# The fourth modulation piece issued ahead of the old states' loads, tokens turned while it arrives, scale and shift split per contraction chunk over two engines

## The edit

The fourth piece, the first projection block and one more piece are now issued right after the tokens, and the 26 loads of old states behind them. The row copies of the first four pieces are split between ScalarE and VectorE (two groups each). TensorE turns the parameter rows and all tokens before it multiplies the fourth piece, into banks that the pieces leave free. The 256 prompt tokens are then scaled and shifted per chunk of 128 channels, chunks 0 to 3 by ScalarE in one activation each and chunks 4 to 7 by VectorE in one operation each, after VectorE's four operations on the sample tokens. The first projection waits chunk by chunk instead of for all of it. The old states are turned between the second and the third projection.

```diff
--- before.py
+++ after.py
@@ -291,6 +291,8 @@
         for key, banks in MG_STEPS.items():
             MG_STEPS[key] = [(mg_n + i, bk) for i, bk in enumerate(banks)]
             mg_n += len(banks)
+        X_FIRST = [(0, 0), (0, 2), (2, 0), (2, 4), (0, 4), (0, 6)]
+        X_BANK = [0, 2, 7, 3, 5, 6]
         GA_STEPS = [(kind, j) for kind in range(2) for j in range(2)]
 
         def level_half(ap, l, odd):
@@ -335,7 +337,7 @@
             return ("ada_mm", i + 1) if kind == "ada" else ("proj_mm", [4, 8, 12, 14, 17, 21, 25, 29][i])
 
         def ada_bank(n):
-            return bank[[3, 4, 6][n % 3] if n < N_ADA1 else n % 3]
+            return bank[[3, 5, 6, 1][n] if n < N_ADA1 else n % 3]
 
 
         RING_BASE = [len(range(i, N_ADA + len(RING_IN), RING)) for i in range(RING)]
@@ -559,12 +561,14 @@
                 ring_load(n)
             load(xs[:, 0:2, :], x_prompt[0].rearrange("(t p) d -> p t d", p=P), "x_in")
             load(xs[:, 2, :], x_sample.rearrange("s t d -> (s t) d"), "x_in")
+            for n in range(RING, 2 * RING):
+                ring_load(n)
             for b in range(RB):
                 load(past_r[NSEQ * b:NSEQ * (b + 1), :], state_rwkv_shift[0, :, 0, tok(b)], "past_in")
             for b in range(QB):
                 load(past_q[24 * (b % 4):24 * (b % 4 + 1), b // 4, :],
                      state_gdn_conv[0, :, :, tok(b)].rearrange("s w c -> (s w) c"), "past_in")
-            for n in range(RING, len(RING_SEQ)):
+            for n in range(2 * RING, len(RING_SEQ)):
                 ring_load(n)
 
 
@@ -753,14 +757,20 @@
                 act.wait_ge(S("ada_mm"), n + 1)
                 if n >= RING:
                     act.wait_ge(S("ada_t"), n - RING + 1)
-                for j in range(4):
+                n_rows = 2 if n < N_ADA1 else 4
+                for j in range(n_rows):
                     rows = slice(32 * j, 32 * j + 9)
                     f(mod_part[rows, n % RING, :], ada_bank(n)[rows, :], ACT.Copy,
-                      "ada_row" if j == 3 else "act_chain", hold=False)
+                      "ada_row" if j == n_rows - 1 else "act_chain", hold=False)
 
             act.wait_ge(S("pool_chain"), n_ident[0])
             for n in range(N_ADA1):
                 mod_rows(n)
+            act.wait_ge(S("mod_ev"), 1)
+            for k in range(4):
+                act.wait_ge(S("x_turned"), k // 2 + 1)
+                f(hT[:, k, 0:SEQ], bank[X_BANK[k // 2]][:, SEQ * (k % 2):SEQ * (k % 2) + SEQ], ACT.Identity, "hT_act",
+                  hold=False, scale=modT[:, 8 + k, 0:1], bias=modT[:, k, 0:1])
             load(w2a2[0:64, :], w2[0], "row_in")
             load(w2a2[64:128, :], a2[0], "row_in")
             load(g2_sb, g2[0], "row_in")
@@ -787,7 +797,7 @@
             def mg(q, key):
                 merge_gates(MG_STEPS.get((q, key), []))
 
-            act.wait_ge(S("past_ev"), 2)
+            act.wait_ge(S("start_ev"), 5)
             load(par[:, 24:40].rearrange("p (w k) -> p w k", w=2),
                  b_ada[0, 3 * D:5 * D].rearrange("(w p k) -> p w k", w=2, p=P), "par_in")
             for n in range(RB):
@@ -1022,16 +1032,21 @@
 
             dve.wait_ge(S("start_t"), 1)
             cp(cT[:, :, :], bank[1][:, 0:72].rearrange("p (k r) -> p k r", r=9), "start_ev")
-            dve.wait_ge(S("pool_chain"), n_const[0])
+            def mod_rows(n):
+
+                dve.wait_ge(S("ada_mm"), n + 1)
+                if n >= RING:
+                    dve.wait_ge(S("ada_t"), n - RING + 1)
+                for j in (2, 3):
+                    rows = slice(32 * j, 32 * j + 9)
+                    cp(mod_part[rows, n % RING, :], ada_bank(n)[rows, :], "start_ev" if j == 3 else None, hold=False)
+
+            dve.wait_ge(S("pool_chain"), n_ident[0])
+            for n in range(3):
+                mod_rows(n)
             dve.wait_ge(S("start_t"), 2)
-            cp(par[:, :], bank[0][:, 0:130], "start_ev")
-            dve.wait_ge(S("start_t"), 3)
-            cp(rwp[:, :, 1 + SEQ:].rearrange("p b (s t) -> p b s t", s=NSEQ)[:, :, :, 0],
-               bank[2][:, 0:112].rearrange("p (b s) -> p b s", s=NSEQ), "past_ev")
-            qs = qkv[:, :, 3 + SEQ:].rearrange("p b (s t) -> p b s t", s=NSEQ)
-            for w in range(3):
-                cp(qs[:, :, :, w], bank[2][:, 112:400].rearrange("p (b s w) -> p b s w", s=NSEQ, w=3)[:, :, :, w],
-                   "past_ev" if w == 2 else None)
+            cp(par[:, :], bank[1][:, 72:202], "start_ev")
+            mod_rows(3)
 
             def mod_blocks(src, b0, b1, plus_one):
                 tt(modT[:, b0:b1, :], src[:, 9 * b0:9 * b1].rearrange("p (b r) -> p b r", r=9),
@@ -1040,7 +1055,7 @@
                     ts(modT[:, b:b + 8, :], modT[:, b:b + 8, :], 1.0, None, ALU.add, name="mod_ev")
 
             dve.wait_ge(S("ada_t"), N_ADA1)
-            mod_blocks(bank[5], 0, 16, [8])
+            mod_blocks(bank[4], 0, 16, [8])
 
             def modulate(before, shift, scale, banks, tiles=range(TILES)):
 
@@ -1060,7 +1075,27 @@
                     tt(out, src, sc, ALU.mult)
                     tt(out, out, sh, ALU.add, "hT")
 
-            modulate(0, 0, 8, [0, 2, 3, 4, 6, 7])
+            for i in (2, 3):
+                k0 = X_FIRST[i][1]
+                dve.wait_ge(S("x_turned"), i + 1)
+                src, out = [v.rearrange("p k (s t) -> p k s t", s=NSEQ) for v in (
+                    bank[X_BANK[i]][:, :].rearrange("p (k t) -> p k t", k=4), hT[:, k0:k0 + 4, tok(2)])]
+                sc, sh = [modT[:, b + k0:b + k0 + 4, 1:9].unsqueeze(3).broadcast_to([P, 4, NSEQ, LS]) for b in (8, 0)]
+                tt(out, src, sc, ALU.mult)
+                tt(out, out, sh, ALU.add, "hT")
+            for k in range(4, KC):
+                dve.wait_ge(S("x_turned"), k // 2 + 3)
+                ts(hT[:, k, 0:SEQ], bank[X_BANK[k // 2 + 2]][:, SEQ * (k % 2):SEQ * (k % 2) + SEQ], modT[:, 8 + k, 0:1],
+                   modT[:, k, 0:1], ALU.mult, ALU.add, "hT", hold=False)
+
+            dve.wait_ge(S("pool_chain"), n_const[0])
+            dve.wait_ge(S("start_t"), 3)
+            cp(rwp[:, :, 1 + SEQ:].rearrange("p b (s t) -> p b s t", s=NSEQ)[:, :, :, 0],
+               bank[1][:, 72:184].rearrange("p (b s) -> p b s", s=NSEQ), "past_ev")
+            qs = qkv[:, :, 3 + SEQ:].rearrange("p b (s t) -> p b s t", s=NSEQ)
+            for w in range(3):
+                cp(qs[:, :, :, w], bank[1][:, 184:472].rearrange("p (b s w) -> p b s w", s=NSEQ, w=3)[:, :, :, w],
+                   "past_ev" if w == 2 else None)
 
 
             for b in range(RB):
@@ -1543,6 +1578,8 @@
 
             def turn_modulation(n):
                 pe.wait_ge(S("ada_row"), n + 1)
+                if n < N_ADA1:
+                    pe.wait_ge(S("start_ev"), [2, 3, 4, 6][n])
                 if 6 <= n < 10:
                     half = slice(64 * (n % 2), 64 * (n % 2) + 64)
                     for k in range(KC):
@@ -1550,35 +1587,52 @@
                         last = mm(bank[3][half, c:c + 9], mod_part[:, n % RING, k:512:KC], part_sel,
                                   start=True, stop=True)
                 for c in range(0 if 6 <= n < 10 else 4):
-                    last = mm(bank[5 if n < N_ADA1 else 3][:, 36 * n + 9 * c:36 * n + 9 * c + 9],
+                    last = mm(bank[4 if n < N_ADA1 else 3][:, 36 * n + 9 * c:36 * n + 9 * c + 9],
                               mod_part[:, n % RING, tok(c)], part_sel, start=True, stop=True)
                 sig(last, "ada_t")
 
-            for n in range(N_ADA1):
-                modulation(n, n)
-                if n:
-                    turn_modulation(n - 1)
-            turn_modulation(N_ADA1 - 1)
-            pe.wait_ge(S("pool_chain"), n_const[0])
+            def turn_first(i):
+                t0, k0 = X_FIRST[i]
+                for j in range(4):
+                    t, k = (j % 2, k0 + j // 2) if t0 == 0 else (2, k0 + j)
+                    last = tr(bank[X_BANK[i]][:, tok(j)], xs[:, t, tok(k)], ident[:, :])
+                sig(last, "x_turned")
+
+            modulation(0, 0)
+            modulation(1, 1)
+            turn_modulation(0)
+            modulation(2, 2)
+            turn_modulation(1)
             pe.wait_ge(S("par_in"), 16 * 8)
-            tr(bank[0][:, 0:110], par_a, ident[0:110, 0:110])
-            sig(tr(bank[0][:, 110:130], par_b, ident[0:20, 0:20]), "start_t")
-            pe.wait_ge(S("past_in"), 16 * (RB + QB))
-            tr(bank[2][:, 0:112], past_r, ident[0:112, 0:112])
-            for a in range(3):
-                last = tr(bank[2][:, 112 + 96 * a:112 + 96 * (a + 1)], past_q[:, a, :], ident[0:96, 0:96])
-            sig(last, "start_t")
+            tr(bank[1][:, 72:182], par_a, ident[0:110, 0:110])
+            sig(tr(bank[1][:, 182:202], par_b, ident[0:20, 0:20]), "start_t")
             pe.wait_ge(S("x_in"), 32)
-            pe.wait_ge(S("start_ev"), 2)
-            pe.wait_ge(S("past_ev"), 2)
-            turn_x([0, 2, 3, 4, 6, 7], "x_turned")
```

(29 more changed lines are left out.)

## The computation

```python
mod = jax.nn.silu(c) @ p['w_ada'] + p['b_ada']                 # c: 9 requests, w_ada: 1024 x 6144
sh1, sc1, ga1, sh2, sc2, ga2 = jnp.split(mod[:, None, :], 6, axis=-1)
h = x * (1.0 + sc1) + sh1
proj = (h @ p['w_in']).astype(jnp.float32)
ya, conv_new, gdn_new = _gdn_branch(proj, conv_buf, gdn_S, p)      # conv_buf: the last 3 q/k/v rows of before
yb, shift_new, rwkv_new = _rwkv7_branch(proj, shift_buf, rwkv_S, p)  # shift_buf: the last row of before
...
x = _layernorm(DN_ALPHA * x + (1.0 + ga1) * mix, p['ln1_g'], p['ln1_b'])
h2 = x * (1.0 + sc2) + sh2
x = _layernorm(DN_ALPHA * x + (1.0 + ga2) * _moe(h2, p), p['ln2_g'], p['ln2_b'])
```

## The kernel as it stood

| what | value |
| --- | --- |
| time, median of 3 runs (lowest to highest) | 1448.04 us (1446.37 to 1448.91) |
| profiled execution: its own time, and its span | 1446.43 us, 1444.4 us |
| TensorE busy | 1247.6 us, 86% of the span |
| VectorE, ScalarE, GpSimd busy | 484.5 us, 231.1 us, 132.7 us |
| TensorE busy in the first of 40 slices (36.1 us each), then the next seven, in tenths | 3, 6 9 9 9 9 9 9 |
| DMA engines busy in the first two slices, in tenths | 9, 5 |
| granted TensorE clock, mean | 0.907 |

### Profiler output for the unedited kernel

The page is one execution under the profiler, slowest core; times in us unless marked ns, Lnnn a source line. Parts: engine busy times, 40 slices in busy tenths (PEclk is TensorE's granted clock), DMA queues, the critical chain, the costliest instruction groups (busy, mean ns, idle before and its releaser), DMA issues. The chain is left out here.

```text
span 1444.4 us, 18560 instructions
## 1 busy us (share of the span) xinstructions
PE 1247.6 (86%) x7612; PEld 713.0 (49%) x7612; DVE 484.5 (34%) x1135; ACT 231.1 (16%) x451; POOL 132.7 (9%) x179
## 2 busy tenths in 40 slices
PE   3699999968889979978969899998888988898866
PEld 1455546547768659654446454443333443444322
DVE  0333266745445326332264122221111111211018
ACT  2021334130211110110002111111111111111000
POOL 6000000020400000000000111111111111111000
PEclk8799889967799989999979999999999999999988
DMA  9544711040250110043334688999999999999763
GB/s 307 185 175 175 279 42 58 1 93 4 59 147 3 46 48 26 1 164 133 117 124 182 258 311 343 419 424 421 412 408 415 395 399 420 391 393 392 269 268 138
DMA packets 94675, 319.31 MB, mean 221 GB/s; under 512 B 21270, under 2 KB 36202, under 8 KB 68860
## 3 DMA queue, kind: packets, MB, share of 16 engines
q1 hardware_dynamic: 80104, 290.10, 51.6%
q0 software_dynamic: 11520, 25.19, 4.5%
q10 hardware_dynamic: 2964, 2.80, 0.6%
HBM read 306.90 MB, written 27.92 MB: 232 GB/s over the span
## 5 line engine op out<-in xcount | busy, mean ns | idle before, releaser
L2136 PE MATMUL bank<-ring,MT 128*64 128x512 f32 (+1 forms) x608 | 206.0, 654 | 48.2 <-issue 48.2
L2136 PEld LDWEIGHTS bank<-ring,MT 128*64 128x64 f32 (+1 forms) x608 | 71.1, 162 | 162.7 <-issue 162.7
L1582 PE MATMUL bank<-hx,ring 128*128 128x384 f32 x416 | 145.5, 513 | 6.5 <-DVE hx L996 5.5
L1461 DVE SCALAR_TENSOR_TENSOR gate<-zs,slot_gate,bank 128x256 f32<-128x256 f32 x40 | 19.2, 480 | 325.0 <-ACT zs L966 325.0
L1582 PEld LDWEIGHTS bank<-hx,ring 128*128 128x128 f32 x416 | 83.4, 202 | 66.1 <-issue 9.7
L2136 PE MATMUL bank<-qr,MT 128*64 128x512 f32 (+1 forms) x208 | 103.6, 657 | 2.7 <-issue 2.7
L2121 PE MATMUL bank<-inv,qr 128*64 128x512 f32 (+1 forms) x304 | 94.9, 597 | 0.0
L2136 PE MATMUL bank<-hx,MT 128*128 128x512 f32 (+1 forms) x208 | 91.7, 594 | 0.0
L1705 PE MATMUL bank<-hx,ring 128*128 128x384 f32 x256 | 88.9, 506 | 0.0
L498 POOL DMA_INDIRECT MT<-h_rows,slot_ids x40 | 40.8, 1020 | 470.1 <-PE bank L2046 450.3
L2121 PE MATMUL bank<-qr 128*64 128x512 f32 (+1 forms) x208 | 73.0, 596 | 0.6 <-ACT qr L970 0.6
(11 more groups left out here) (408 smaller groups left out, 1722.5 us busy)
## 6 DMA issues: line engine op xcount, KB each, us to landing
ring<-in_we_gate_dram SPq DMA_DIRECT2D x38, 1024.0 KB, 13.2
ring<-in_we_up_dram SPq DMA_DIRECT2D x38, 1024.0 KB, 24.1
inv<-in_we_down_dram SPq DMA_DIRECT2D x38, 1024.0 KB, 22.7
qr<-in_we_down_dram SPq DMA_DIRECT2D x26, 1024.0 KB, 23.7
ring<-in_w_ada_dram SPq DMA_DIRECT2D x12, 2048.0 KB, 14.2
ring<-in_w_in_dram SPq DMA_DIRECT2D x7, 2048.0 KB, 9.1
qr<-in_we_gate_dram SPq DMA_DIRECT2D x13, 1024.0 KB, 15.4
qr<-in_we_up_dram SPq DMA_DIRECT2D x13, 1024.0 KB, 26.6
```

The costliest lines, as they stand in the source:

```text
L1461: V.scalar_tensor_tensor(out=act_t[:, j % 2, :], in0=sil[:, j % 2, :], scalar=slot_gate[:, j % 6:j % 6 + 1], in1=gu_bank(j)[:, DE:2 * DE], ...
L1582: last = mm(bank[4 + n % 4][:, 0:T], ring[:, u, k, tok(c)], hT[:, k, :], start=(k == 0), stop=(k == KC - 1))
L2136: last = mm(two(gu_bank(j)[rows, :]), hgT[:, j % 2, k, rows], gu_w[slot][:, :, k, :], start=(k == 0), stop=(k == KC - 1))
```

## Measured

New time over old: 0.9885, so faster.

The changed kernel takes 1431.45 us, the median of 4 runs (1429.91 to 1433.46), against 1448.47 us before: a ratio of 0.9885 with a 95% interval of 0.9866 to 0.9904, that is 14 to 19 us less. The execution that was profiled took 1433.46 us, the slowest of the four, and the one shown of before (1446.43 us) lay 2.0 us under its median; so the two traces lie only 13.0 us apart.

A forecast was written before the change was run, and what follows sets the result against it. The prediction took the DMA engines to bound the start first, then a serial tail of 20.4 us. First projection 16.0 us earlier, less about 1.1 for old states, left 14.9 us: 1433 us, range 1428.5 to 1438.5.

The forecast's parts named there:

- TensorE would go on at once when the fourth piece lands: Start of the kernel: the fourth piece's landing, at 34.5 us, lets TensorE go on; no wait for token turning was counted.
- the forecast took 14.9 us off: Whole kernel: first projection 16.0 us earlier, less about 1.1 us for turning old states between projections, leaves 14.9 us.
- the forecast start of the first projection: End of the start: TensorE begins its first projection at 42.6 us instead of 58.61, 16.0 us earlier.
- The fourth piece was to land at 34.5 us: Start loads: 9.96 MB at 307 GB/s is 32.4 us, taken as 34.5 for shared engines, 3.7 us earlier than before.
- The terms behind the landing: Landing to first projection: rows turned at 40.6 us, then 0.6 for bias and one and two operations of 0.69.
- Turning the old states between the projections was to cost 1.1 us: Between projections: turning the old states, now standing there, takes about 1.1 us from the 16.0 us gained.
- they were to land in time: Old states' loads, now queued later: they should land well before the second projection ends.
- the way to a slower kernel: Second to third projection: old states arrive near 75 us, TensorE some 5 us behind, 1453 us; chance of slower 0.03.
- The shift was to run through to the end: Behind the start: TensorE is busy and its progress releases loads, so the whole shift lasts, bar some microseconds of clock.

## Review

### Why the prediction was right

The prediction was 1433 us, from 1428.5 to 1438.5, with 0.93 for faster; 1431.45 was measured, and 1431.71 in a second set of runs. It was right in sign and size, and in its mechanism; one step of the way to the first projection, that TensorE would go on at once when the fourth piece lands, was not. That the time came out so near is in part luck: the forecast took 14.9 us off, the medians moved by 17.0, and the two traces below miss the forecast start of the first projection by 2.3 us on either side. The changed kernel was traced in two executions, called the first (1433.46 us) and the second (1426.20 us) here; the trace of before is that of an execution of 1446.43 us.

**The main cause.** The kernel gained its time before the first projection, by letting TensorE start it 13.8 us (first trace, 44.85 instead of 58.61) to 18.3 us (second trace, 40.30) earlier; at 600 us it still led by 12.8 and 16.7 us. The largest single part is VectorE's scale and shift: before, 8.72 us passed from its first operation on the tokens to the projection, now 1.57, since ScalarE takes four chunks, VectorE does its four in one operation each, and TensorE starts when the first chunk is there. That is 7.2 of the 13.8 us in the first trace. With scale and shift put back whole on VectorE, the stretch from the fourth product to the first projection grew from 6.79 to 14.05 us, with TensorE's clock full in both while it turned the tokens; the lead at 600 us fell from 16.7 to 10.1 us, and the median rose by less, from 1431.71 to 1435.40 us. With the split alone put into the kernel before, the lead at 600 us was 4.9 us, because the turning of the tokens then ended last. The median fell by more, from 1446.55 to 1438.35 us, but in the trace 2.8 us of that came at the beginning of the expert stage, which the split does not touch: TensorE's clock stayed at 1.00 there, and fell to 0.79 in the trace of before. The rest, read from the two timelines: 2.9 us of parameters and old states taken out of the tail, 1.0 of row copies, 0.8 of waiting for turned tokens, 0.6 of a shorter product, and 1.3 to 4.7 of an earlier start of the product. Row copies and old states were not tried by themselves.

**The fourth piece was to land at 34.5 us instead of 38.25, limited by the bytes ahead of it and not by its issue.** It landed at 34.0, and at 33.4 in the second trace: issued 11 to 12 us earlier, it came 4.2 to 4.8 us earlier. The forecast reckoned with 307 GB/s throughout, but the order of the loads changed the rate: before, the engines moved 229 GB/s from 27 to 33 us, with the small loads of old states ahead of the piece, and now 393; with the loads put back into the old order it was 244, and the piece landed at 38.3. The Trainium skill, page "DMA: Bandwidth & Descriptors", section "Queues, rings and completion order", says that each DMA engine takes the descriptors of one queue in their order; the first trace agrees, as far as the landings tell: prompt tokens at 27.0, sample tokens at 28.6, the fourth piece at 34.0 and the first projection block at 40.2 us, in the order of their issue.

**TensorE was to go on with its product at the landing.** This is the step that failed in the first trace: the product started at 36.97, 3 us late, because TensorE was turning tokens ahead of it at 1.2 GHz (granted clock 0.50 from 30 to 35 us, TensorE busy throughout). The forecast put the turning beside the load and gave it no time of its own, without asking whether it would end before the landing. In the second trace, of the same program, the clock was 1.00 in that stretch, twelve turnings took 1.5 instead of 2.8 us, and TensorE waited for the piece from 33.1 to 33.51. With the loads put back into the old order the time was 1434.83 us, 3.1 above the changed kernel beside it; in the traces that order moves the first projection by 0.4 or 5.0 us, and the lead at 600 us by 0.7 or 4.5 us, by which of the two traces of the changed kernel it is compared with.

**The first projection was to start at 42.6 us.** It started at 44.85 in the first trace and 40.30 in the second, on either side. The terms behind the landing were about right: 6.1 us forecast until the rows are turned, 5.7 and 4.6 measured; 2.0 until the projection starts, 2.2 measured in both.

**Turning the old states between the projections was to cost 1.1 us, and they were to land in time.** The first four projections with it took 0.8 us longer than before (23.45 against 22.62), of which the turning itself held TensorE for 0.35 us (57.51 to 57.86). TensorE did not wait for the old states; the way to a slower kernel, in which they arrive only near 75 us, did not come about.

**The shift was to run through to the end, but for some microseconds of clock.** It did: 12.9 us at 176 us, 12.5 at 1382 us in the first trace. In the second trace of the changed kernel the shift went from 16.6 us at 305 to 19.8 at 1373 us, and of these 3.2 us 2.7 came at the beginning of the expert stage, where the clock was 1.00 in the second trace and 0.81 to 0.85 in the first.

**What is left open.** Executions of one kernel spread by 3 to 8 us, and four to six of them do not resolve parts of 2 us. Turning the tokens ahead of the piece shows no gain by itself: with them turned behind it the median was 1429.90 us. With that and the old load order together the first projection stood at 50.50 us in one trace (a lead of 8.2 us at 600 us, where the old order alone had 12.2), but the median of 1436.11 was no worse than with the old order alone.

### What to carry to other kernels

At the start of a kernel, follow the chain from the last load that is waited for to the first dense product: what runs serially behind the landing can be worth more than the landing itself (here 12.5 us of 13.8 in the first trace). Splitting an elementwise stage over two engines and by the chunk that the next product reads, so that the product starts on the first chunk, took 7.2 of the stage's 8.7 us off the path here. Done alone it moved the product by 4.6 us, because the work beside it then ended last. Work moved in front of a load's consumer must end before the load lands also at the lower clock, or it becomes the new wait, as it did here for 3 us. And where the clock differs between executions, compare how far ahead the same instruction stands in two traces, not only the times: a stage that an edit does not touch gave 2.5 to 2.8 us to some of these kernels and nothing to others.

### What was not expected of the hardware

TensorE's clock at one place of one program differs between executions. From 30 to 35 us the granted clock was 0.50 in one execution of the changed kernel, with TensorE busy for all of it, and 1.00 in the next, with TensorE busy for 4.6 us; the first projection started at 44.85 and 40.30 us, and the executions took 1433.46 and 1426.20 us. In the first, TensorE had waited 2.06 us for the third piece until 24.84 us, and the clock fell between 25 and 27 us (mean 0.63). In the second it had waited just as long, 2.27 us until 24.29; that piece's product took 3.60 us, as long as a product of the same shape took before at a clock of 0.50, although the granted clock reads 1.00 from 24 to 29 us, and the turnings from 29.44 us on ran at the full pace. So both executions had a slow stretch, at different times, and the wait ahead of it does not tell them apart; what does stays open. The Trainium skill, page "TensorE: Matmul & The Clock Gate", section "Part 1: The HAM clock gate (the "warmup" mystery)", says that the same kernel shows a different number of slow matmuls from run to run. These two traces agree. The start moved by 4.6 us, of which the piece's earlier landing (33.4 instead of 34.0) accounts for 0.6; the rest, about a quarter of the change's gain, is put down to the clock: TensorE's turning held the product from the landing to 36.97 us in the first trace, and the product and its copies took 3.05 instead of 1.97 us.
